# Grouped values in two scaled 16-bit parts for head 0 and in 32 bits for head 1; differential products in 32 bits with one copy of each block

### What does this kernel compute?

```python
def gqa_attention(q, k, v):
    def block(qb):
        s = jnp.einsum('bqkgd,bskd->bkgqs', qb, k).astype(jnp.float32) * scale
        p = jax.nn.softmax(s, axis=-1).astype(v.dtype)
        return jnp.einsum('bkgqs,bskd->bqkgd', p, v)
    ...
def diff_attention(q1, q2, k1, k2, v, lam):
    def block(qs):
        ...
        p = (jax.nn.softmax(s1, axis=-1) - lam * jax.nn.softmax(s2, axis=-1)).astype(v.dtype)
        return jnp.einsum('bhqs,bshe->bqhe', p, v)
    ...
```

### What was edited?

The values of the grouped heads, 128 columns, are kept in 32 bits. VectorE takes their peak, GpSimd carries the peaks of the 128 partitions through DRAM and back to every partition, VectorE makes a scale (a power of two) from them, and two scaled float16 parts (kv_hi, kv_lo) are made beside the projections; the 32-bit values are scaled in place. Head 0 of a grouped pair takes three 16-bit products a block: both parts of the probabilities with kv_hi, the rounded part with kv_lo. Head 1 takes one 32-bit product a block, from one 32-bit copy of the transposed block by ScalarE. The differential steps take one 32-bit product a block, from one 32-bit copy by VectorE, with the values in 32 bits as they come from the projection.

```diff
-MAP_SCALE = 2.0 ** 6
+VALUE_UNIT = 2.0 ** -12
...
-        probT = stage[:, 4:6, :].bitcast(F16).rearrange("p h (s k q) -> p h s k q", s=2, q=P)
+        probT = stage[:, 4:6, :].rearrange("p h (k q) -> p h k q", q=P)
+        probT16 = stage[:, 4, :].bitcast(F16).rearrange("p (s k q) -> p s k q", s=2, q=P)
...
-            v = [sb(f"v{i}", [P, T, 640], BF16, attn) for i in range(3)]
+            v = sb("v", [P, T, 640], F32, attn)
+            kv_hi = sb("kv_hi", [P, T, P], F16, attn)
+            kv_lo = sb("kv_lo", [P, T, P], F16, attn)
+            kv_all = sb("kv_all", [P, P], F32, attn)
+            kv_peak = sb("kv_peak", [P, 1], F32, attn)
+            kv_unit = sb("kv_unit", [P, 1], F32, attn)
+            kv_scale = sb("kv_scale", [P, 1], F32, attn)
+            kv_out = sb("kv_out", [P, 1], F32, attn)
...
+                pool.wait_ge(kv_peak_done.sem, kv_peak_done.at(l, 0))
+                pool.dma_start(kv_peaks[at(l), :].rearrange("o p -> p o"), kv_peak[:, :]).then_inc(kv_sent.sem, 16)
+                pool.wait_ge(kv_sent.sem, (l + 1) * 16)
+                if l:
+                    pool.wait_ge(kv_step.sem, kv_step.at(l - 1, 0))
+                pool.dma_start(kv_all[:, :], row(kv_peaks[l, :])).then_inc(kv_back.sem, 16)
...
-            def second_part(l, g, t):
-
-                act.wait_ge(v_rest.sem, v_rest.at(l, t if g == G_KV else T + t))
-                out, rest = (v[1][:, t, 0:P], v_rest_kv) if g == G_KV else (v[1][:, t, P:P + DIFF_V], v_rest_dv)
-                act.activation(out, rest[t % 2], ACT.Copy).then_inc(v1_done.sem, 1)
-
...
             def exp(l, e, t, h):
...
+                if e - 2 >= GROUPED:
+                    act.wait_ge(pT_tr[0].sem, pT_tr[0].at(l, e - 2))
+                elif e >= 2:
+                    act.wait_ge(pT_tr[h].sem, pT_tr[h].at(l, e - 2))
...
-            def probT_high(l, e, t, h, b, scale):
-
+            def values_high(l):
+
+                act.wait_ge(kv_scaled.sem, kv_scaled.at(l, 0))
+                act.activation(kv_hi[:, :, :], v[:, :, 0:P], ACT.Copy,
+                               scale=kv_scale[:, :]).then_inc(kv_hi_done.sem, 1)
+
+            def values_scaled(l):
+
+                act.wait_ge(kv_lo_done.sem, kv_lo_done.at(l, 0))
+                act.activation(v[:, :, 0:P], v[:, :, 0:P], ACT.Copy, scale=kv_scale[:, :]).then_inc(kv_ready.sem, 1)
+
+            def probT_high(l, e, t):
 
                 nk = seq_of(t)[1] // P
-                act.wait_ge(pT_tr[h].sem, pT_tr[h].at(l, e))
-                act.activation(probT[:, b, 0, 0:nk, :],
-                               bank[:, BANK_PT + b, 0:nk * P].rearrange("p (k q) -> p k q", q=P), ACT.Copy,
-                               scale=scale).then_inc(pT_hi[h].sem, 1)
+                act.wait_ge(pT_tr[0].sem, pT_tr[0].at(l, e))
+                act.activation(probT16[:, 0, 0:nk, :],
+                               bank[:, BANK_PT, 0:nk * P].rearrange("p (k q) -> p k q", q=P), ACT.Copy,
+                               scale=P_SCALE).then_inc(pT_hi.sem, 1)
+
+            def probT_copy(l, e, t):
+
+                nk = seq_of(t)[1] // P
+                act.wait_ge(pT_tr[1].sem, pT_tr[1].at(l, e))
+                act.activation(probT[:, 1, 0:nk, :],
+                               bank[:, BANK_PT + 1, 0:nk * P].rearrange("p (k q) -> p k q", q=P), ACT.Copy,
+                               scale=P_SCALE).then_inc(pT_done[1].sem, 1)
 
             def grouped_step(l, e):
 
                 p, t = divmod(e, T)
-                probT_high(l, e, t, 0, 0, P_SCALE)
+                probT_high(l, e, t)
                 if mixed_at(e):
                     mixT_high(l, *mixed_at(e), True)
                 for h in range(2):
                     exp(l, e + 1, (t + 1) % T, h)
-                probT_high(l, e, t, 1, 1, P_SCALE)
+                probT_copy(l, e, t)
 
             def squares(l, p, t):
...
-                probT_high(l, e, t, 0, t % 2, map_scale[:, :])
...
+                        if g == G_DV and c == 0:
+                            values_high(l)
+                        if g == G_DV and c == 2:
+                            values_scaled(l)
...
-            def value_place(g, t):
-
-                if g == G_KV:
-                    return slice(0, P), bank[:, t, P:2 * P], v_rest_kv[t % 2]
-                return slice(P, P + DIFF_V), bank[:, t, :], v_rest_dv[t % 2]
-
-            def value_rest(l, g, t):
-
-                e = t if g == G_KV else T + t
-                cols, src, rest = value_place(g, t)
-                dve.wait_ge(v0_done.sem, v0_done.at(l, e))
-                if e >= 2:
-                    dve.wait_ge(v2_done.sem, v2_done.at(l, e - 2))
-                dve.tensor_tensor(rest, src, v[0][:, t, cols], ALU.subtract).then_inc(v_rest.sem, 1)
-
-            def third_part(l, g, t):
-
-                e = t if g == G_KV else T + t
-                cols, _, rest = value_place(g, t)
-                dve.wait_ge(v1_done.sem, v1_done.at(l, e))
...
-                    if t < T and g in (G_KV, G_DV):
-                        value_rest(l, g, t)
...
-                    if t and g in (G_KV, G_DV):
-                        third_part(l, g, t - 1)
...
-            def probT_low(l, e, t, h, b, scale):
+            def probT_low(l, e, t):
 
                 nk = seq_of(t)[1] // P
-                dve.wait_ge(pT_hi[h].sem, pT_hi[h].at(l, e))
-                dve.scalar_tensor_tensor(probT[:, b, 1, 0:nk, :],
-                                         bank[:, BANK_PT + b, 0:nk * P].rearrange("p (k q) -> p k q", q=P), scale,
-                                         probT[:, b, 0, 0:nk, :], ALU.mult, ALU.subtract).then_inc(pT_lo[h].sem, 1)
+                dve.wait_ge(pT_hi.sem, pT_hi.at(l, e))
+                dve.scalar_tensor_tensor(probT16[:, 1, 0:nk, :],
+                                         bank[:, BANK_PT, 0:nk * P].rearrange("p (k q) -> p k q", q=P), P_SCALE,
+                                         probT16[:, 0, 0:nk, :], ALU.mult, ALU.subtract).then_inc(pT_done[0].sem, 1)
+
+            def values_peak(l):
+
+                dve.wait_ge(v_done.sem, v_done.at(l, T - 1))
+                if l:
+                    dve.wait_ge(kv_sent.sem, l * 16)
+                dve.tensor_reduce(kv_peak[:, :], v[:, :, 0:P], AX.XY, ALU.max,
+                                  apply_absolute_value=True).then_inc(kv_peak_done.sem, 1)
+
+            def values_scale(l):
+
+                dve.wait_ge(kv_back.sem, (l + 1) * 16)
+                dve.tensor_reduce(kv_unit[:, :], kv_all[:, :], AX.X, ALU.max).then_inc(kv_step.sem, 1)
+                dve.wait_ge(kv_step.sem, kv_step.at(l, 0))
+                dve.tensor_scalar(kv_unit[:, :], kv_unit[:, :], SMALLEST, VALUE_UNIT, ALU.max,
+                                  ALU.mult).then_inc(kv_step.sem, 1)
+                dve.wait_ge(kv_step.sem, kv_step.at(l, 1))
+                dve.tensor_tensor(kv_unit[:, :].bitcast(I32), kv_unit[:, :].bitcast(I32), exponent[:, :],
+                                  ALU.bitwise_and).then_inc(kv_step.sem, 1)
+                dve.wait_ge(kv_step.sem, kv_step.at(l, 2))
+                dve.tensor_scalar(kv_out[:, :], kv_unit[:, :], 1 / P_SCALE, None, ALU.mult).then_inc(kv_step.sem, 1)
+                dve.reciprocal(kv_scale[:, :], kv_unit[:, :]).then_inc(kv_scaled.sem, 1)
+                dve.wait_ge(kv_step.sem, kv_step.at(l, 3))
+
+            def values_low(l):
+
+                dve.wait_ge(kv_hi_done.sem, kv_hi_done.at(l, 0))
+                dve.scalar_tensor_tensor(kv_lo[:, :, :], v[:, :, 0:P], kv_scale[:, :], kv_hi[:, :, :], ALU.mult,
+                                         ALU.subtract).then_inc(kv_lo_done.sem, 1)
+
+            def map_copy(l, e, t):
+
+                nk = seq_of(t)[1] // P
+                b = t % 2
+                dve.wait_ge(pT_tr[0].sem, pT_tr[0].at(l, e))
+                dve.tensor_scalar(probT[:, b, 0:nk, :],
+                                  bank[:, BANK_PT + b, 0:nk * P].rearrange("p (k q) -> p k q", q=P), map_scale[:, :],
+                                  None, ALU.mult).then_inc(pT_done[0].sem, 1)
 
...
+                dve.wait_ge(inv_done.sem, inv_done.at(l, e))
                 dve.wait_ge(o_done.sem, o_done.at(l, e))
                 dve.scalar_tensor_tensor(mix[:, t, :].rearrange("p (h d) -> p h d", d=HD),
                                          bank[:, BANK_O + t % 2, 0:P].rearrange("p (h d) -> p h d", d=HD),
-                                         1 / P_SCALE, spread(inv_sum[:, t, :], 2, HD), ALU.mult,
+                                         kv_out[:, :], spread(inv_sum[:, t, :], 2, HD), ALU.mult,
                                          ALU.mult).then_inc(mix_gqa.sem, 1)
 
             def grouped_step(l, e):
 
                 p, t = divmod(e, T)
-                if e:
-                    probT_low(l, e - 1, (t - 1) % T, 1, 1, P_SCALE)
-                probT_low(l, e, t, 0, 0, P_SCALE)
+                probT_low(l, e, t)
...
```

(93 more changed lines are left out.)

### What did one profiled run look like?

One profiled execution on the slowest core, in us unless ns is written; L12 is line 12 of the kernel. 1 busy time (PEld: TensorE's weight loads), 2 busy tenths in 40 slices (PEclk: granted clock), 3 DMA queues, 4 the chain that ended last, 5 costly groups with the idle time before them and its releaser, 6 DMA issues. The chain is left out here.

```text
span 1777.5 us, 28997 instructions
## 1 busy us (share of the span) xinstructions
PE 1719.0 (97%) x11280; PEld 1265.2 (71%) x11280; DVE 1313.6 (74%) x2132; ACT 826.1 (46%) x1772; POOL 360.5 (20%) x522
## 2 busy tenths in 40 slices
PE   7999999999999999999999999999999999999998
PEld 6787777776676767666787877777665757575756
DVE  6687888776877777766667778886877777777565
ACT  5233777745434333334333347775445252525252
POOL 4321336432010101000024114363400101010000
PEclk9999999999999999999999999999999999999999
DMA  6373000102152525231234720002022524252222
GB/s 194 118 164 120 14 14 14 60 24 83 49 178 61 178 62 178 62 95 48 72 101 103 201 63 26 2 25 72 1 84 72 166 74 166 73 166 73 72 84 83
DMA packets 135303, 155.16 MB, mean 87 GB/s; under 512 B 5472, under 2 KB 97760, under 8 KB 135168
## 3 DMA queue, kind: packets, MB, share of 16 engines
q1 hardware_dynamic: 120240, 101.79, 20.1%
q0 software_dynamic: 14496, 49.96, 8.5%
q10 hardware_dynamic: 432, 1.57, 0.2%
HBM read 150.15 MB, written 3.15 MB: 86 GB/s over the span
## 5 line engine op out<-in xcount | busy, mean ns | idle before, releaser
L1904 PE MATMUL bank<-w_hi,hT_hi 128*128 128x512 f32 (+1 forms) x624 | 245.8, 394 | 10.8 <-DVE x L1683 7.2
L1906 PE MATMUL bank<-w_hi,hT_lo 128*128 128x512 f32 (+1 forms) x624 | 234.3, 376 | 0.0
L1905 PE MATMUL bank<-w_lo,hT_hi 128*128 128x512 f32 (+1 forms) x624 | 233.8, 375 | 0.0
L1904 PEld LDWEIGHTS bank<-w_hi,hT_hi 128*128 128x128 f32 x624 | 118.0, 189 | 45.9 <-DVE x L1683 10.8
L711 POOL DMA_DIRECT2D probe_f<-in_w_gate_up_dram x48 | 34.2, 713 | 505.0 <-DVE w_lo L1388 297.1
L1906 PEld LDWEIGHTS bank<-w_hi,hT_lo 128*128 128x128 f32 x624 | 118.0, 189 | 21.8
L1905 PEld LDWEIGHTS bank<-w_lo,hT_hi 128*128 128x128 f32 x624 | 118.4, 190 | 17.0
L2226 PE MATMUL bank<-half_hi,w_hi 128*128 128x384 f16 x368 | 120.0, 326 | 2.6 <-ACT stage L1027 1.8
L1998 PE MATMUL bank<-v,stage 128*128 128x64 bf16 (+1 forms) x2400 | 116.7, 203 | 3.5 <-DVE stage L1600 3.5
L2230 PE MATMUL bank<-half_hi,w_lo 128*128 128x384 f16 x368 | 120.0, 326 | 0.0
L2228 PE MATMUL bank<-half_lo,w_hi 128*128 128x384 f16 x368 | 120.0, 326 | 0.0
(11 more groups left out here) (244 smaller groups left out, 4506.7 us busy)
## 6 DMA issues: line engine op xcount, KB each, us to landing
probe_f<-in_w_gate_up_dram POOLq DMA_DIRECT2D x48, 512.0 KB, 5.3
x_raw<-in_w_gate_up_dram SPq DMA_DIRECT2D x44, 512.0 KB, 4.7
w_raw<-in_w_gate_up_dram SPq DMA_DIRECT2D x44, 512.0 KB, 4.9
w_raw<-in_w_in_dram SPq DMA_DIRECT2D x36, 512.0 KB, 3.9
w_raw<-in_w_down_dram SPq DMA_DIRECT2D x36, 512.0 KB, 4.0
probe_a<-in_w_gate_up_dram POOLq DMA_DIRECT2D x32, 512.0 KB, 5.8
w_raw<-in_w_out_dram SPq DMA_DIRECT2D x16, 512.0 KB, 3.8
probe_a<-in_w_gate_up_dram POOLq DMA_DIRECT2D x16, 256.0 KB, 4.5
```

What stands on the lines that cost most here:

```text
L1904: pe.matmul(out, a_hi, b_hi, start=first, stop=False)
L1905: pe.matmul(out, a_hi, b_lo, start=False, stop=False)
L1906: return pe.matmul(out, a_lo, b_hi, start=False, stop=last)
```

### What were the times without the change?

| | before |
|---|---|
| time, median of 3 (lowest to highest) | 1780.52 us (1778.88 to 1784.87) |
| profiled execution: its own time, and its span | 1779.49 us, 1777.5 us |
| granted TensorE clock over the span | 0.994 |
| TensorE products busy | 1719.0 us (97%) |
| VectorE busy | 1313.6 us (74%) |
| ScalarE busy | 826.1 us (46%) |
| GpSimd busy | 360.5 us (20%) |

### What happened to the run time?

Change in run time: +0.39%.

The changed kernel takes 1789.16 us (median of 10 runs, 1786.02 to 1794.58) against 1781.7 us before (10 runs, 1778.53 to 1785.95): 1.0039 times as long, 95% interval 1.0029 to 1.0049. That is 7.5 us slower, where 24 us faster was forecast. The profiled execution has a span of 1786.1 us against 1777.5 us.

The account below looks back on a forecast made before the run. TensorE was taken to bound the attention; head 0 (9.6 us), head 1 (5), differential heads (10) and at most 2 more, less 1 for the exchange, sum near -24 us: 1757 us, 8 times in 10 between 1741 and 1790.

Parts of the forecast that it names:

- peak exchange: Added exchange and scaling of the value peaks, beside the projections: given 1 us of cost.
- Head 1: Grouped steps: one 32-bit product of 64 columns at 117 ns replaces five 16-bit ones at 150 ns; 5 us won.
- The prediction's own rival: 32-bit weights do not load beside products: 350 ns either width, head 1 loses 32 us, some 1810 us; slower 0.16.
- head 0: Grouped steps: three 16-bit products instead of five, 60 ns x 160 blocks, 9.6 us won.
- four passes for true FP32: Skill page's rule for 32-bit products on TensorE: an estimate of 120 and 240 ns, about 24 us saved.
- the lost remainder pass: VectorE in a grouped step loses one pass of about 0.69 us; with the value remainders, 2 us more at most.
- Differential heads: Differential steps: one 32-bit product of 128 columns at 235 ns replaces five 16-bit ones at 300 ns; 10 us won.
- the remainders of the values: Remainders written after the projection go; together with VectorE's spared pass, 2 us more won at most.

### Why was the prediction wrong?

**The main cause: the peak exchange, taken at 1 us, cost 16 us.** The prediction said that the exchange of the value peaks through DRAM and the scaling run beside the projections, and gave both 1 us. Its data does run beside them; its place in GpSimd's list does not. GpSimd issued the send, stood 8.20 us until it had landed, and only then issued the read-back and the loads of the next weight probe. VectorE works its list in order, stood 8.8 us (9.1 us in the second layer) for the probe, and the rotary steps behind it were late, so TensorE's wait for them rose from 1.0 to 9.3 us in the first layer's projections and from 0.8 to 8.6 us in the second's, and its granted clock fell behind these waits (0.66 over 100 to 105 us, where the kernel before has 1.00). With the send moved to where the peaks were long ready and the read-back put behind the three probe loads, all else unchanged, the kernel took 1772.89 us instead of 1789.16 us. That is 0.9948 of the kernel before (0.9934 to 0.9963): the change without this wait is a gain of about 8.5 us. The price stood in the trace of the kernel before, where GpSimd stands 9.87 us for a like exchange of the weight probe's peaks.

The Trainium skill, page "DMA: Bandwidth & Descriptors", section "Anatomy of one DMA — SWDGE (gpsimd) path", puts the fixed cost of a transfer at about 2 us. Here the wait for a send of 128 values of 4 bytes was 8.20 us in the first layer and 8.60 us in the second; the measurement decides.

**Head 1: the sign was wrong, and by price this term was off by more than the exchange.** The prediction let the price of a 32-bit product go with its columns, 117 ns for 64 and 235 ns for 128, and counted 5 us won. The product runs as two records, 117 ns apart for 64 columns and 124 ns for 128: 235 ns a block for 64 columns against 150 ns for five 16-bit products, so by TensorE's price 85 ns x 160 blocks = 13.6 us lost. With the product taken over 128 columns the kernel was only 2.3 us slower than with 64. The prediction's own rival, that weights in 32 bits do not load beside the products and either width costs 350 ns, had the width right and the price too high. The records of the weight loads are 192 ns for these products and 98 ns for the 16-bit ones; that the loads set the price fits this, but no run separates them. No run changes head 1 alone from five 16-bit products to one 32-bit product. The nearest pair is the differential part alone (1769.74 us) and the whole change with the exchange moved (1772.89 us): there the grouped part of the change, head 0 included, lost about 1.2 us a layer, where 7 us a layer won were forecast.

The Trainium skill, page "FP8 and Floating Point Precision", section "TensorE Precision Notes", speaks of four passes for true FP32. The estimate by it, four times the 30 and 60 ns of a 16-bit product, 120 and 240 ns, comes near the trace for 128 columns (248 ns) and not for 64 (235 ns).

**Head 1 again: the trade with VectorE.** The forecast treated the lost remainder pass as worth little. With the exchange moved and head 1 in three 16-bit products the kernel took 1763.47 us, 9.4 us less than with its 32-bit product, not the 23 us of the price (235 ns against 90 ns for three 16-bit products, 145 ns x 160): VectorE was then busy 60.8 of the 66.6 us of the grouped stretch and TensorE waited for it. The 32-bit product is the slower choice here, by less than TensorE's time says.

**Differential heads: right in price, part of it paid back in time.** 235 ns a block were forecast and 248 ns measured, so (302 - 248) ns x 160 = 8.6 us of TensorE's time in both layers, 10 us forecast. The first layer's stretch became 2.4 us shorter, not 4.3 us. In both kernels TensorE stands about 2.1 us for the output projection's bank near the end of the stretch (at 346 us before, at 349 us after); after the change the granted clock fell behind it, which over 350 to 355 us (0.66 granted) cost 1.7 us. In the kernel before it did not fall there. Why, no run shows. In the second layer it did not fall after the change either, and from the first transpose of the differential steps to the last they took 85.2 us instead of 88.7 us, 3.5 us less.

**A gain that was not forecast: the start of the attention.** The prediction gave the remainders of the values, with the spared pass, 2 us at most. They held TensorE at the start of the first layer's attention, and its clock fell to 1.2 GHz for about 7 us. With only the differential part of the change on the old kernel (1769.74 us, 0.9927 of before), the first layer's grouped stretch shortened from 74.0 to 70.1 us with its products unchanged: 3.9 us, of which 1.4 us is waiting and the rest fits the lower clock. In the second layer the same run gained 1.8 us; there TensorE still stood 2.10 us ahead of the attention, and the clock was low for 3.4 us instead of 6.8 us.

The account over both layers, in us: by their prices on TensorE head 0 -9.6, head 1 +13.6 and differential -8.6; the lower clock in the first layer's differential steps +1.7; the start of the attention -5.7, by the run with the differential part alone; the exchange +17.4, by the traces with and without its wait; +1.5 that the projections still lost with the exchange moved. That is +10.3 against +7.5 between the medians and +8.6 between the two profiled executions. Behind the second layer's attention, where the change does nothing, the changed kernel was 1.3 us shorter; where the rest lies is not shown. Against the forecast the two large errors are head 1, +13.6 for -5 by price, and the exchange, +17.4 for +1. The exchange decided the sign: without its wait the kernel is faster than before.

### What carries over to other kernels?

A transfer that an engine waits for costs that engine's whole list, not only the one who needs the data: before adding a round trip, look in the old trace for one of its kind, look at what the next instructions of the same queue feed, and put the send where the data is ready and the read-back behind the loads that others wait for. A full 32-bit product of 64 columns was here hardly cheaper than one of 128 (235 and 248 ns); price it by a product of its own type and width, not by a transpose. Taking work off an engine that is "not the bottleneck" pays where that engine ends last for a moment, here at the start of the attention, and a gain measured in one layer need not repeat in the next (3.9 and 1.8 us).

### What was not expected of the hardware?

- A 32-bit product shows as two TensorE records, 117 ns apart for 64 columns and about 124 ns for 128, while a 32-bit transpose of 128 columns is one record and about 117 ns.
- 512 bytes sent from 128 partitions to DRAM took GpSimd 8.2 to 8.6 us of waiting, and a like send in the kernel before 9.85 to 9.87 us.
- A wait of TensorE of 2.14 us was followed by a fall of the granted clock to 0.50 in the changed kernel (350.0 to 353.4 us), and one of 2.18 us at the same place in the kernel before by none. Ahead of the first layer's attention in the kernel before, the clock fell at 188.1 us, between two waits of 1.38 us, and was back at 194.9 us.
